# Differential attention's turns two steps later, first weights in parts, one weight load moved ahead

## The edit

It has three parts.

*Turns.* In `beside` the even turn goes from r = 0 to r = 2, the odd one from r = 3 to r = 5, the turn of results from r = 6 to r = 8 (behind the value projections of 6 and 7). In DVE's list the copy of the even pair goes behind the scaling of the odd pair (for c = 3 also behind the end of the first block), and the copy of the odd pair behind the scaling of the results (for c = 0 also behind the end of the first block). ACT's copy of the results goes behind the value copy of r = 8. The scores' waits for turned pairs are spread over three places.

*First weights.* The first gate and up weight are loaded in four parts: the first 128 columns of both, with semaphores of their own, then the other 384 of both. PE waits for the first parts at c = 0 and for the rest at c = 1. SP issues the second quarter of the tokens only when the up weight has landed and the third when the first down weight has landed; the fourth quarter and the constants stand behind these in its list.

*One load.* POOL issues `("a", 2, 6)` ahead of the two squares and powers and not behind them.

```diff
 # ffn_pe
+        if tb == 0 and f == 0 and g == 0 and c == 0:
+            pe.wait_ge(K.s_w0[0], 16)
+        elif tb == 0 and c == (1 if f == 0 and g == 0 else 0):
+            pe.wait_ge(*sem_at(K, K.wplan[("f", f, g, "g")]))
         if c == 0:
-            if tb == 0:
-                pe.wait_ge(*sem_at(K, K.wplan[("f", f, g, "g")]))
...
+def first_weights(K, kind):
+    key = ("f", 0, 0, "gu"[kind])
+    return (x.rearrange("p (k c) -> p k c", k=8) for x in (fslot(K, 0, K.wplan[key][0])[:, 0:4096], load_source(K, key)))
 # ffn_pool
-        load(pool, K, loads[0])
-        load(pool, K, loads[1])
+        for kind in (0, 1):
+            dst, src = first_weights(K, kind)
+            pool.dma_start(out=dst[:, :, 0:128], in_=src[:, :, 0:128]).then_inc(K.s_w0[kind], 16)
+        for kind in (0, 1):
+            dst, src = first_weights(K, kind)
+            pool.dma_start(out=dst[:, :, 128:512], in_=src[:, :, 128:512]).then_inc(K.s_w[K.wplan[loads[kind]][0]], 16)
 # diff_pe, scores
         if i == 0:
             pe.wait_ge(K.d_tc, 8 * h + 5)
         elif i == 9:
+            pe.wait_ge(K.d_tc, 8 * h + 6)
+        elif i == 18:
             pe.wait_ge(K.d_tc, 8 * h + 8)
 # diff_pe, beside
-        if r == 0 and 1 <= C <= 28:
+        if r == 2 and 1 <= C <= 28:
             turn(2 * C + 6)
-        if r == 3 and 1 <= C <= 28:
+        if r == 5 and 1 <= C <= 28:
             turn(2 * C + 7)
-        if r == 6 and 1 <= C < 32:
-            turn_results(C - 1)
         if r in (6, 7) and ahead:
...
+        if r == 8 and 1 <= C < 32:
+            turn_results(C - 1)
 # diff_act
-        if r == 6 and C >= 1:
-            copy_results(C - 1)
         if r == 8 and C < 28:
             copy_v(C + 4)
+        if r == 8 and C >= 1:
+            copy_results(C - 1)
 # diff_dve
-        if turned:
-            copy_turned(2 * C + 6)
         if C > 0:
             block_end(2 * C - 1)
         if turned:
             scale(2 * C + 7)
         if c == 3 and C < 32:
             block_end(2 * C)
+        if turned:
+            copy_turned(2 * C + 6)
         if c == 2 and C < 32:
             block_end(2 * C)
         if new:
             rotate_parts(2 * C + 8)
-        if turned:
-            copy_turned(2 * C + 7)
         if c == 1 and C < 32:
             block_end(2 * C)
...
             end_scale(2 * C - 1)
         if c == 0 and C < 32:
             block_end(2 * C)
+        if turned:
+            copy_turned(2 * C + 7)
         if new:
             rotate_parts(2 * C + 9)
 # mem_pool
     load(pool, K, ("m", "kv", 2))
+    load(pool, K, ("a", 2, 6))
     mem_square_pool(pool, K, 2, (K.m_pow, 2))
...
     mem_power_pool(pool, K, 3, (K.m_pow, 3))
-    load(pool, K, ("a", 2, 6))
 # init_sp
     for q in range(1, 4):
+        if q < 3:
+            sp.wait_ge(*sem_at(K, K.wplan[("f", 0, 0, "ud"[q - 1])]))
```

More of the change, by code:

```diff
@@ L305, in up @@
         ins.then_inc(K.f_gate, 1)
-        if g < 5 and tb == 0 and c == 0:
+        if tb == 0 and f == 0 and g == 0 and c == 0:
+            pe.wait_ge(K.s_w0[1], 16)
+        elif g < 5 and tb == 0 and c == (1 if f == 0 and g == 0 else 0):
             pe.wait_ge(*sem_at(K, K.wplan[("f", f, g, "u")]))
@@ L2150, in build_program @@
         K.s_mem = [sem(f"s_mem{i}") for i in range(2)]
+        K.s_w0 = [sem(f"s_w0{q}") for q in range(2)]
         K.s_x = [sem(f"s_x{q}") for q in range(4)]
```

## The computation

```
x = x + 1/2 * SwiGLU_a(RMSNorm(x))
h = RMSNorm(x);  columns = h @ w_in      (retention, differential attention, memory, 3 gates)
A: retention, 4 heads, in chunks
B: differential attention: 8 heads, 2x64 query/key columns, 128 value columns;
   q and k normed and partly rotated; two softmaxes p0, p1 under a chunk-causal mask;
   a = p0 - lam * p1;  out = RMSNorm(a @ v)
C: cross-attention into 256 memory tokens, 4 heads
merged = sum over branches of sigmoid(gate) * (branch @ its w_o);  x = x + merged @ w_out
x = x + 1/2 * SwiGLU_b(RMSNorm(x));  x = RMSNorm(x)
```

## Where the time went without the edit

| | us |
|---|---|
| median of 3 runs (2715.17 to 2727.71) | 2724.2 |
| the profiled execution | 2714.37 |
| its span, on the slowest core (4) | 2712.8 |
| the eight cores' spans | 2696.2 to 2712.8 |
| PE busy | 2455.7 (91%) |
| DVE busy | 1379.6 (51%) |
| ACT busy | 980.6 (36%) |
| POOL busy | 502.6 (19%) |

### Profiler output for the unedited kernel

How to read it: one execution, slowest core, us unless ns; L and a number is a source line. 1 busy time by engine, 2 the same in 40 slices (tenths; PEclk the granted TensorE clock), 3 DMA queues, 4 the chain that set the end, 5 groups by cost and what they waited for, 6 DMA issues and landing times.

```text
span 2712.8 us, 46464 instructions; the slowest of 8 cores (2696.2 to 2712.8 us)
## 1 busy us (share of the span) xinstructions
PE 2455.7 (91%) x15408; PEld 1247.3 (46%) x15408; DVE 1379.6 (51%) x2971; ACT 980.6 (36%) x1518; POOL 502.6 (19%) x681
## 2 busy tenths in 40 slices
PE   3999999979999997997888888888999999999996
PEld 1444444334444443445666666543443454444442
DVE  1444455556556553215777777633473353443346
ACT  3311111334444443112767666741372151111113
POOL 1100000010110111004555555411350020000002
PEclk9999999989999998998999999989999999999998
DMA  8333201240321203221000000014303552233003
GB/s 203 46 47 51 45 8 27 78 93 1 47 31 18 32 1 47 41 41 25 14 14 14 10 10 10 9 40 62 56 9 62 113 103 37 44 47 47 9 1 125
DMA packets 87206, 116.51 MB, mean 43 GB/s; under 512 B 2880, under 2 KB 77632, under 8 KB 86976
## 3 DMA queue, kind: packets, MB, share of 16 engines
q0 software_dynamic: 76272, 76.58, 18.9%
q1 hardware_dynamic: 10704, 36.95, 4.0%
HBM read 173.33 MB, written 16.78 MB: 70 GB/s over the span
## 4 chain that ended last, share of the span: by engine, by line
PE 78%; DVE 10%; issue 5%; DMA 4%; ACT 2%; POOL 2%; DVEq 0%; ACTq 0%; POOLq 0%; SPq 0%
PE ps L304 11%; PE ps L311 11%; PE ps L327 11%; PE ps L836 8%; PE ps L575 8%; PE ps L569 6%; PE ps L831 4%; PE ps L1277 3%; PE ps L659 2%; PE ps L1200 2%; PE ps L1252 2%; DMA sb_slot<-ffn_u 2%; PE ps L1828 2%; PE ps L1184 1%; DVE sb_X L1470 1%
## 5 line engine op out<-in xcount | busy, mean ns | idle before, releaser
L369 ACT ACTIVATE sb_arena<-ps 128x512 f32<-128x512 f32 x176 | 104.8, 596 | 761.1 <-PE ps L304 761.1
L400 DVE TENSOR_TENSOR sb_arena<-sb_arena,ps 128x512 bf16<-128x512 f32 x176 | 121.0, 688 | 488.1 <-PE ps L311 480.0
L1368 ACT ACTIVATE sb_X<-ps 128x1024 bf16<-128x1024 f32 (+1 forms) x288 | 274.7, 975 | 111.2 <-PE ps L1277 106.4
L836 PE MATMUL ps<-sb_slot,sb_HT 128*128 128x512 bf16 x1024 | 244.5, 383 | 14.6 <-ACT sb_arena L927 7.7
L311 PE MATMUL ps<-sb_HT,sb_slot 128*128 128x512 bf16 x896 | 216.0, 385 | 13.7 <-DMA sb_slot<-ffn_u 13.7
L327 PE MATMUL ps<-sb_slot,sb_arena 128*128 128x512 bf16 x960 | 217.0, 381 | 4.9 <-DVE sb_X L407 4.7
L407 DVE SCALAR_TENSOR_TENSOR sb_X<-ps,sb_X 128x512 f32<-128x512 f32 x288 | 193.4, 687 | 29.1 <-PE ps L327 22.9
L304 PE MATMUL ps<-sb_HT,sb_slot 128*128 128x512 bf16 x768 | 190.0, 392 | 11.7 <-DMA sb_slot<-ffn_g 6.8
L569 PE MATMUL ps<-sb_HT,sb_slot 128*128 128x512 bf16 x768 | 187.5, 388 | 11.9 <-DMA sb_slot<-app_w 7.5
L575 PE MATMUL ps<-sb_arena,sb_slot 128*128 128x512 bf16 x768 | 185.5, 385 | 0.0
L1277 PE MATMUL ps<-sb_X 128*128 128x130 bf16 x2176 | 180.0, 225 | 3.8 <-DVE sb_arena L1456 1.9
(11 more groups left out here) (233 smaller groups left out, 3834.4 us busy)
## 6 DMA issues: line engine op xcount, KB each, us to landing
xs<-sb_X SPq DMA_DIRECT2D x4, 2048.0 KB, 7.6
sb_slot<-app_w POOLq DMA_DIRECT2D x16, 512.0 KB, 5.4
y<-sb_X SPq DMA_DIRECT2D x16, 512.0 KB, 2.8
sb_slot<-ffn_d POOLq DMA_DIRECT2D x7, 1024.0 KB, 15.0
sb_slot<-ffn_u POOLq DMA_DIRECT2D x6, 1024.0 KB, 12.8
sb_X<-x SPq DMA_DIRECT2D x3, 2048.0 KB, 28.7
sb_slot<-app_r POOLq DMA_DIRECT2D x8, 768.0 KB, 8.2
sb_slot<-diff POOLq DMA_DIRECT2D x8, 768.0 KB, 7.3
```

Source lines behind the costliest of these rows:

```text
L400: dve.tensor_tensor(K.AT[b % 2][:, c, :], K.SG[cnt % 2], K.ps[2 + cnt % 2], ALU.mult).then_inc(K.f_mul, 1)
L836: ins = pe.matmul(ps[bank], K.HT[:, k, ts_], w[:, k, :], start=k == 0, stop=k == 7)
L1368: act.activation(K.PT[s_ % 3][:, :, 0:n], K.ps2[s_ % 2][:, :, 0:n], AF.Exp, scale=0.125).then_inc(K.d_exp, 1)
```

## A guess before measuring

TensorE was taken to carry most of the chain of waits, so gains come from its idle time. -37 - 5.6 - 9.2 = -52 us from 2714.4 gave 2662, plus 10 for a median 2672; range 2646 to 2711, forecast's own 2650 to 2688.

## Timing with the edit

Change in run time: -2.6%.

The changed kernel takes 2650.6 us (median of 4 runs, 2648.57 to 2653.19) against 2721.5 us for the kernel before (4 runs, 2715.17 to 2727.71). The ratio is 0.974, 95% interval 0.9713 to 0.9767: 71 us faster, where I forecast 2672 us.

The account below looks back on a forecast made before the run.

Parts of the forecast that it names:

- Part 1: Differential attention: turns two steps later remove TensorE waits, -37 us; ends -64 and -13.
- seven heads gain 7 x 5.9: Differential attention: a head costs 58.7 us for 64.64; seven heads that project the next one gain 41 us.
- the 4 us charged for ACT's copy of the results: Differential attention: the later copy delays the next exp, 0.15 us in each of 28 groups, 4 us in all.
- Part 2: Start: split first weights and held-back tokens let block 1 start at 59.7, not 65.34, -5.6 us; ends -10 and +2.
- The sum's own terms: Start: each engine's packets take 6.0, 0.7, 6.8 and 10.9 us, 24.4 from about 2 us; up weight landed at 28.
- two chunks' worth: Start, between tile 4's transposes and block 1: TensorE runs two chunks at the lower clock, 3.4 us more.
- 53, 85 and 100 said: First weight loads: ns a packet assumed for 256 bytes, 768 bytes and 1 KB.
- Part 3: Second output pass: one weight load issued 15 us earlier removes 7.5 + 1.7 = 9.2 us; ends -7.5 and -11.
- The last 10 us: Whole kernel: the median lies 10 us above the profiled run, so 2662 became a forecast of 2672.
- DVE did not become the bound: Rival, differential attention: the bound passes to VectorE with GpSimd, turns gain only 15 us, 2694 us; chance 0.23.
- The lockstep: Rival, differential attention: TensorE and ScalarE in lockstep at step 8, 2.4 us lost per group, 2738 us; chance 0.05.
- Only part 3 is left: Rival, whole kernel: turn waits only change name, tokens land at 48, only the earlier load gains, 2715 us; chance 0.08.

Follow-up runs that it names:

- `turns_only`: Kernel before, with query and key turns two steps later and VectorE's new order, results' turn left at step 6; ratio 1.0214, differential stage 621.7 us.
- `hold_nosplit`: Changed kernel with the first gate and up weights loaded whole, later tokens still held back; ratio to before 0.9814, block 1 at 56.2 us.
- `part2`: Kernel before, with only the first weights split and the later tokens held back; ratio to before 1.004.
- `results_only`: Kernel before, with only the turn of results and its copy two steps later; ratio 0.9922, differential stage 538.2 us.
- `parts13`: Changed kernel with first weights whole and tokens not held back; ratio to before 0.9738.
- `parts13_tab`: Changed kernel with first weights whole, tokens not held back, and the second to fourth table loads issued 9 table steps sooner; ratio to before 0.9674.
- `after_ends_tab`: Changed kernel with the even block's end copies sooner and the table loads sooner; ratio to before 0.9743, differential stage 501.6 us.
- `split_nohold`: Changed kernel with first weights still in parts but later tokens not held back; ratio to before 0.9766, block 1 at 68.8 us.
- `best`: Changed kernel with first weights whole, later tokens still held back, table loads and end copies sooner; ratio to before 0.9689.

## Looking back

### Why the prediction was right, and where it was not

The forecast of 2672 had its own range of 2650 to 2688, and 2650.6 lies at its very edge; part 1, which that forecast held between -25 and -50, came out beyond that.

**Part 1, mechanism right, size too small** (-37 said, -53 measured). What was to show it came: no waits of the turns in c = 0 and 1; new waits of the values of 1.27 us in c = 3 (1.4 said) and 0.90 in c = 2 (0.7 said); a head of 58.7 us (58.7 said). The step that failed is "seven heads gain 7 x 5.9". I priced all seven by the one head of the earlier trace rows, and that was one at full clock. The view of stretches, one head each (three rows of before, then two of the changed kernel):

```profile
1404.90:1469.50 64.60, 55.81 (x722) 1.00 0.09 14
...
1534.10:1601.20 67.10, 58.69 (x722) 0.95 0.06 10
...
1732.50:1792.50 60.00, 41.70 (x467) 0.85 0.07 10
```

```profile
1506.50:1564.80 58.30, 55.36 (x724) 1.00 0.08 11
...
1681.60:1738.20 56.60, 38.34 (x474) 0.95 0.07 11
```

The seven heads of before sum to 458.4 us, 5.9 more than seven times 64.64: in several of them the clock fell for a while to its lower level (1.2 GHz), and PE was busy up to 58.7 us for the same matmuls. In the changed kernel the heads after the first run at 1.00 and take 58.1 to 58.7 us, busy 55.3 to 55.6. The last head, for which I had counted nothing, gains 3.4 us, all of it busy time. And of the 4 us charged for ACT's copy of the results little came: the scores wait 9.5 us for the exp where they waited 8.1. 41 + 5.9 + 3.4, and some 2 us from heads a little under 58.7, make the 53. That the clock follows the waits was not only argued: `turns_only` brings the waits back and the clock falls to 0.87.

**Part 2, right at its place.** Up weight at 30.1 us (28 said), square of tile 4 at 41.5 (40), its transposes at 45.2 (44.1), block 1 at 59.5 on this core (59.7) and 6.1 us sooner on the mean (5.6 said).

That 59.5 and 59.7 agree is in part luck. The sum's own terms give 26.4 us for the up weight (24.4 from 2 us on), not 28. The packets of its second part (768 bytes) run until 29.7 us, and by then 579 packets of the down weight's 1 KB, issued behind it on the same queue, have begun, the first at 23.3 us: it seems that some engines are at the next load before others have done this one. At the 100 ns a packet found below that is 3.6 us an engine which the sum, made for an average engine, doesn't have. Against that, from the transposes to block 1 it took 14.3 us and not 15.6, as only one set of eight matmuls ran at the lower clock (3.56 us, then 1.89) and not two chunks' worth. What I had not seen is the table load behind it, whose waits scatter by 4 us.

The packets in the changed kernel 11 to 15 us (mostly pieces of 256 bytes), 18 to 26 us (mostly 768 bytes), then in `hold_nosplit` 12 to 26 us (1 KB):

```profile
q0 software_dynamic: 1731, 0.49, 127.2%
...
q0 software_dynamic: 1502, 1.17, 112.6%
```

```profile
q0 software_dynamic: 2244, 2.27, 111.9%
```

A share above 100% of 16 engines says that packets overlap on an engine, so a packet's own time is more than the time it adds. An engine finished one in 4 x 16 / 1731 = 37 ns, 8 x 16 / 1502 = 85 and 14 x 16 / 2244 = 100 ns, for 53, 85 and 100 said; the 53 was the own time of a packet in a row at 16.5%. By these the split costs 128 x (37 + 85 - 100) = 2.8 us an engine; 2.2 to 3.7 were measured. A small piece takes 0.37 of a full one's time for a little over a quarter of its bytes, one of 768 bytes 0.85 for three quarters. The Trainium skill's rule on short pieces ("DMA: Bandwidth & Descriptors", Specifications) sets the limit at 512 bytes. The trace agrees that the shortest cost most for their bytes, but a price per byte above the full one's is seen at 768 bytes too.

**Part 3, right.** 9.0 us on the mean of the cores, 8.3 on the two slowest; 9.2 said. No kernel has part 3 alone, but the pass takes 138.8 to 140.6 us in the four without it (before, `part2`, `turns_only`, `results_only`) and 130.9 to 131.6 in seven with it (changed, `parts13`, `parts13_tab`, `after_ends_tab`, `hold_nosplit`, `split_nohold`, `best`), whatever else these change; in the three others with it two cores ran at the granted clock of 0.81 in this pass.

**The last 10 us** failed as a step: I took the median of before to lie 10 us above its profiled run and gave the same to the changed kernel. Its profiled run was the slowest of its four, 2.6 us above the median. The sum's 2662 compares with 2653.2, and 12.6 of the 21 us by which the forecast missed are this step. The 71 us of the medians are 61 between the two profiled executions. Why the slowest core scatters less in the changed kernel I did not settle.

**The rivals.** DVE did not become the bound: in the stage it still waits for PE, 30.2 us at the end copies, and the copies of the turns that waited 37.5 no longer do. The lockstep is real, but at step 6, where the change has just moved the results away from; at step 8, where I put it, the odd copy is done in time. "Only part 3 is left" is out.

### What to carry to other kernels

Price a wait on TensorE by its idle time and by the clock of the stretch: read several repeats of a loop before one of them is made the unit, and count the gain by a repeat at full clock as the least. When two steps share a bank and an engine's written order, ask what the one left behind will wait for: the turns' half of this move alone cost 61 us, the results' half alone won 22, and the whole saved 53. Here the transfer that had to come first did best with the engines to itself; cut into small pieces beside a queue of large packets it came later.

### What the runs showed that I had not expected

That idle time of 23 us more, in waits of 3 us, brought 42 us of busy time with it (granted clock 0.96 to 0.87). That the turns of two queues, packet for packet as in the earlier trace rows, let the size of the pieces set the share (1063 to 1063 packets, 0.27 to 4.23 MB). And that a load of one small table, whose buffer had been free 9 steps before it was issued, was worth 16 us.
